# Feed-forward gate and up: high and low activation rows in one 512-column product, halves added on VectorE

**Profiler page.** The page is one execution under the profiler, slowest core; times in us unless marked ns, Lnnn a source line. Parts: engine busy times, 40 slices in busy tenths (PEclk is TensorE's granted clock), DMA queues, the critical chain, the costliest instruction groups (busy, mean ns, idle before and its releaser), DMA issues.

```text
span 1655.6 us, 30055 instructions
## 1 busy us (share of the span) xinstructions
PE 1606.9 (97%) x11794; PEld 1428.9 (86%) x11794; DVE 1166.3 (70%) x1347; ACT 964.4 (58%) x1258; POOL 26.5 (2%) x37
## 2 busy tenths in 40 slices
PE   6999999999989999999999999999999999999998
PEld 6988999899879999899889998998778888888886
DVE  5677767654557666786764545877559888989887
ACT  5666555555555455754454335734557777777775
POOL 0000000000000000110000000200000000000000
PEclk9999999999999999999999999999899999999999
DMA  6535455434415555352255554531439999999994
GB/s 253 184 138 178 178 190 190 178 128 177 155 51 195 186 183 197 132 184 102 70 186 195 186 182 148 186 125 57 153 136 365 350 358 362 358 358 351 355 373 161
DMA packets 48529, 339.15 MB, mean 205 GB/s; under 512 B 5824, under 2 KB 6000, under 8 KB 8496
## 3 DMA queue, kind: packets, MB, share of 16 engines
q1 hardware_dynamic: 46368, 330.94, 54.5%
q0 software_dynamic: 2064, 6.83, 1.4%
HBM read 336.66 MB, written 1.10 MB: 204 GB/s over the span
## 4 chain that ended last, share of the span: by engine, by line
PE 88%; DVE 5%; ACT 4%; issue 1%; DMA 1%; SPq 0%; DVEq 0%; ACTq 0%
PE PS L1670 23%; PE PS L831 19%; PE PS L1571 16%; PE PS L1689 11%; PE PS L1589 8%; PE PS L1220 2%; PE PS L910 1%; DVE MWL L2541 1%; PE PS L1532 1%; ACT MWH L1836 1%; PE PS L1620 1%; ACT HN L1765 1%; DVE ARENA L2924 1%; PE PS L1554 1%; DMA W<-in_weights 1%
## 5 line engine op out<-in xcount | busy, mean ns | idle before, releaser
L3131 DVE TENSOR_TENSOR EWL<-W,EWH 128x2048 fp32r<-128x2048 f32 x144 | 329.2, 2291 | 45.5 <-ACT EWH L2309 45.5
L2309 ACT ACTIVATE EWH<-W 128x2048 fp32r<-128x2048 f32 x144 | 276.2, 1919 | 67.1 <-PE PS L1589 36.9
L1670 PE MATMUL PS<-HTH,WH 128*128 128x256 f32 x1056 | 298.1, 282 | 1.6 <-DVE HTL L2507 1.6
L2536 DVE TENSOR_TENSOR WL<-W,WH 128x2048 fp32r<-128x2048 f32 x99 | 226.6, 2289 | 102.5 <-ACT WH L1818 101.8
L1670 PE MATMUL PS<-HTH,WL 128*128 128x256 f32 x1056 | 296.6, 281 | 0.0
L1670 PE MATMUL PS<-HTL,WH 128*128 128x256 f32 x1056 | 296.5, 281 | 0.0
L2541 DVE TENSOR_TENSOR MWL<-W,MWH 128x1024 fp32r<-128x1024 f32 x138 | 173.0, 1258 | 122.5 <-ACT MWH L1836 120.1
L1836 ACT ACTIVATE MWH<-W 128x1024 fp32r<-128x1024 f32 x138 | 144.6, 1055 | 166.9 <-PE PS L831 166.8
L1818 ACT ACTIVATE WH<-W 128x2048 fp32r<-128x2048 f32 x99 | 189.3, 1915 | 60.2 <-PE PS L1670 32.7
L1670 PEld LDWEIGHTS PS<-HTH,WH 128*128 128x128 f32 x1056 | 198.8, 188 | 4.5 <-issue 2.2
L1670 PEld LDWEIGHTS PS<-HTL,WH 128*128 128x128 f32 x1056 | 199.0, 188 | 1.1
(11 more groups left out here) (344 smaller groups left out, 2803.0 us busy)
## 6 DMA issues: line engine op xcount, KB each, us to landing
W<-in_weights SPq DMA_DIRECT2D x312, 1024.0 KB, 5.2
ARENA<-rows_m POOLq DMA_DIRECT2D x8, 192.0 KB, 5.3
ARENA<-rows_m POOLq DMA_DIRECT2D x2, 768.0 KB, 10.3
CS<-in_consts POOLq DMA_DIRECT2D x3, 403.0 KB, 4.5
X<-in_x SPq DMA_DIRECT2D x2, 512.0 KB, 3.7
out<-X SPq DMA_DIRECT2D x4, 256.0 KB, 2.8
PR<-in_params SPq DMA_DIRECT2D x1, 830.0 KB, 8.7
CS<-in_consts POOLq DMA_DIRECT2D x2, 403.5 KB, 4.6
```

The lines of the kernel that those rows point to most:

```text
L1670: ins = mm(PS[b][:, c * 256:(c + 1) * 256], wt[:, sl, o:o + P], ht[:, kk, :], start=(kk == 0 and n == 0), stop=(kk == KC - 1 and n == 2))
L2309: A(EWH[tile % SPLIT][:, :], tile_ap(w0 + tile), ACT.Copy).then_inc(sem("moe_hi"), 1)
L2536: TT(WL[:, j % SPLIT, :], tile_ap(t), WH[:, j % SPLIT, :].bitcast(F32), SUB).then_inc(lo_done, 2)
L3131: TT(EWL[tile % SPLIT][:, :], tile_ap(w0 + tile), EWH[tile % SPLIT][:, :].bitcast(F32), SUB).then_inc(sem("moe_lo"), 1)
```

**Timings so far.**

| | before |
|---|---|
| median of 3 runs (lowest to highest) | 1657.6 us (1652.64 to 1658.69) |
| the profiled execution: its time / its span | 1657.52 us / 1655.6 us |
| TensorE matmul busy | 1606.9 us (97%) |
| VectorE busy | 1166.3 us (70%) |
| ScalarE busy | 964.4 us (58%) |
| granted TensorE clock, mean | 0.993 of full speed |
| chain that ended last, by engine | PE 88%, DVE 5%, ACT 4%, issue 1%, DMA 1% |
| of it, up products (L1670) / down products (L1689) | 23% / 11% |

**Task.**

```python
# ffn0, ffn1 (d_ff = 2816): u = h @ w_up  (gate and value halves, 2 * 2816 columns)
u = causal_conv3(u, conv_w) + conv_b        # per channel, along the tokens
g, v = split(u)
x = x + (silu(g) * v) @ w_down

# ffn2
x = x + (silu(h @ w_gate) * (h @ w_up)) @ w_down
```

**Patch.** The activations' high and low parts become one tensor HTB with a part axis, so that one matmul with WH as weights streams 512 columns, 256 of HTH and 256 of HTL, into a whole PSUM bank; WL by HTH (256 columns) is added to the bank's first half. Each 128-channel unit of each half now has its own bank (4 to 7), and each bank is used in every group. VectorE copies the second half of a bank to a new tile U in SBUF and adds the first half to it (`joined`); taps, bias and silu read U instead of PSUM. The weight splits are put ahead of the taps on ScalarE and VectorE. The down products are unchanged.

```diff
 TensorE, up
-                            for n, (wt, ht) in enumerate(((WH, HTH), (WH, HTL), (WL, HTH))):
-                                ins = mm(PS[b][:, c * 256:(c + 1) * 256], wt[:, sl, o:o + P], ht[:, kk, :],
-                                         start=(kk == 0 and n == 0), stop=(kk == KC - 1 and n == 2))
-                    ins.then_inc(w_used, 1)
+                            mm(PS[b][:, :], WH[:, sl, o:o + P], HTB[:, :, kk, :], start=(kk == 0), stop=False, skip_group_check=True)
+                            ins = mm(PS[b][:, 0:256], WL[:, sl, o:o + P], HTH[:, kk, :], start=False, stop=(kk == KC - 1),
+                                     skip_group_check=True)
+                        ins.then_inc(w_used if c else sem(name + "_unit"), 1)
 ScalarE, group, conv
                     for half, dst in enumerate((ff.YG, ff.YV)):
-                        if half:
-                            act.wait_ge(w_used, w0 + j + 2 + dt)
+                        split(half + (3 if first else 3 * gs + 2), i)
+                        await_units(half, gs, i)
                         for c in range(2):
-                            ins = A(dst[:, hb, c, :], PS[b + half][:, c * 256:(c + 1) * 256], ACT.Identity, scale=col(2), bias=col(3))
+                            ins = A(dst[:, hb, c, :], ff.U[:, hb, half, c, :], ACT.Identity, scale=col(2), bias=col(3))
                         ins.then_inc(sc, 1)
-                        split(j + 3 + half, i)
 VectorE
+            def joined(half, gs, i, first):
+                for c in range(2):
+                    b = 4 + 2 * half + c
+                    if c:
+                        dve.wait_ge(w_used, w0 + (half if first else 3 * gs - 1 + half) + 1 + 3 * body * i)
+                    else:
+                        dve.wait_ge(sem(name + "_unit"), 2 * gs + half + 1 + 2 * body * i)
+                    dve.tensor_copy(ff.U[:, gs % 2, half, c, :], PS[b][:, 256:512]).then_inc(sem(name + "_lo_half"), 1)
+                    dve.wait_ge(sem(name + "_lo_half"), 4 * gs + 2 * half + c + 1 + 4 * body * i)
+                    TT(ff.U[:, gs % 2, half, c, :], ff.U[:, gs % 2, half, c, :], PS[b][:, 0:256], ADD).then_inc(free[b], 1)
 VectorE, group, conv
                     for half, Y in enumerate((ff.YG, ff.YV)):
+                        joined(half, gs, i, first)
+                        split(j + half, i)
                         dve.wait_ge(sc, 3 * gs + 1 + half + 3 * body * i)
                         for s in (1, 2):
                             ...
-                                ins = STT(Y[:, hb, c, s:256], PS[b + half][:, c * 256:c * 256 + 256 - s], w, Y[:, hb, c, s:256], MUL, ADD)
+                                STT(Y[:, hb, c, s:256], ff.U[:, hb, half, c, 0:256 - s], w, Y[:, hb, c, s:256], MUL, ADD).then_inc(sv, 1)
-                        split(j + 3 + half, i)
 VectorE, group, plain gated unit (ffn2)
-                    split(j + 3, i)
-                    TT(f(ff.GH[:, hb]), f(ff.SG[:, hb]), PS[b + 1][:, :], MUL).then_inc(free[b + 1], 1)
-                    split(j + 4, i)
+                    joined(0, gs, i, first)
+                    split(j, i)
+                    joined(1, gs, i, first)
+                    TT(f(ff.GH[:, hb]), f(ff.SG[:, hb]), f(ff.U[:, hb, 1]), MUL).then_inc(sv, 1)
+                    split(j + 1, i)
```

More of the change, by code:

```diff
@@ L147, in build @@
     HN = nc.alloc_sbuf_tensor("HN", [P, NT, D], F32)
-    HT = nc.alloc_sbuf_tensor("HT", [P, KC, S], F32)
-    ht_at = nc.sbuf_base - 4 * KC * S
-    HTL = nc.alloc_sbuf_tensor("HTL", [P, KC, S], F32R)
+    HTB = nc.alloc_sbuf_tensor("HTB", [P, 2, KC, S], F32R)
+    ht_at = nc.sbuf_base - 4 * 2 * KC * S
     htl_at = nc.sbuf_base - 4 * KC * S
+    HTH, HTL = HTB[:, 0], HTB[:, 1]
     W = nc.alloc_sbuf_tensor("W", [P, RING, KC * TW], F32)
@@ L164, in build @@
     arena_at = nc.sbuf_base - 4 * ARENA_N
-    HTH = nc.alloc_sbuf_tensor_at("HTH", [P, KC, S], F32R, offset=ht_at)
+    HT = nc.alloc_sbuf_tensor_at("HT", [P, KC, S], F32, offset=ht_at)
     MWH = nc.alloc_sbuf_tensor_at("MWH", [P, SPLIT, HALF], F32R, offset=mw_at)
@@ L170, in build @@
     assert 2 * SPLIT * HALF <= (RING - RAW) * KC * TW
-    ff_n = 4 * 2 * 512
+    ff_n = 6 * 2 * 512
     gh_n, wh_n = 2 * 512, SPLIT * KC * TW
@@ L430, in plan_ffn @@
         ffn_k0[n] = list(n_use)
-        for g in range(groups):
-            n_use[4 + 2 * (g % 2)] += 1
-            n_use[5 + 2 * (g % 2)] += 1
+        for b in range(4, 8):
+            n_use[b] += groups
         plan_y(n, BASE[n] + 3 * groups - 1)
@@ L571, in build @@
     ff.YV = a(2 * 512).rearrange("p (b c t) -> p b c t", b=2, c=2)
+    ff.U = a(2 * 1024).rearrange("p (b h c t) -> p b h c t", b=2, h=2, c=2)
     mo = NS()
@@ L1658, in up @@
                     j = half if first else 3 * gs - 1 + half
-                    b, sl = 4 + 2 * (gs % 2) + half, j % SPLIT
+                    sl = j % SPLIT
                     await_split(j, i)
-                    k = k0[b] + gs // 2
-                    if not (isinstance(k, int) and k == 0):
-                        pe.wait_ge(free[b], k + (body // 2) * i)
                     for c in range(2):
+                        b = 4 + 2 * half + c
+                        pe.wait_ge(free[b], k0[b] + gs + body * i)
                         for kk in range(KC):
@@ L2387, in split, with await_units @@
                     hi(name, j, i)
+            def await_units(half, gs, i):
+                for b in (4 + 2 * half, 5 + 2 * half):
+                    act.wait_ge(free[b], k0[b] + gs + 1 + body * i)
             def group(gs, i, first=False):
[L2391 to L2394, removed]
+                hb = gs % 2
                 if kind != "conv":
-                    act.wait_ge(free[b + 1], k0[b + 1] + gs // 2 + dk)
-                    A(f(ff.SG[:, hb]), PS[b][:, :], ACT.Silu).then_inc(free[b], 1)
-                    split(j + 3, i)
-                    split(j + 4, i)
-                    act.wait_ge(free[b + 1], k0[b + 1] + gs // 2 + 1 + dk)
+                    split(0 + (3 if first else 3 * gs + 2), i)
+                    await_units(0, gs, i)
+                    A(f(ff.SG[:, hb]), f(ff.U[:, hb, 0]), ACT.Silu).then_inc(sc, 1)
+                    split(1 + (3 if first else 3 * gs + 2), i)
+                    act.wait_ge(sv, gs + 1 + body * i)
                 else:
                     if gs >= 2:
-                        act.wait_ge(sv, 7 * (gs - 1) + 7 * body * i)
+                        act.wait_ge(sv, 9 * (gs - 1) + 9 * body * i)
                     off = PRM["conv0" if name == "ffn0" else "conv1"][0]
                     for half, dst in enumerate((ff.YG, ff.YV)):
-                        if half:
-                            act.wait_ge(w_used, w0 + j + 2 + dt)
+                        split(half + (3 if first else 3 * gs + 2), i)
+                        await_units(half, gs, i)
                         for c in range(2):
@@ L2411, in group @@
                                 PR[:, bass.ds(8 * body * i + (unit + k), 1)]
-                            ins = A(dst[:, hb, c, :], PS[b + half][:, c * 256:(c + 1) * 256], ACT.Identity, scale=col(2), bias=col(3))
+                            ins = A(dst[:, hb, c, :], ff.U[:, hb, half, c, :], ACT.Identity, scale=col(2), bias=col(3))
                         ins.then_inc(sc, 1)
-                        split(j + 3 + half, i)
-                    act.wait_ge(sv, 7 * gs + 3 + 7 * body * i)
-                    act.wait_ge(free[b], k0[b] + gs // 2 + 1 + dk)
+                    act.wait_ge(sv, 9 * gs + 4 + 9 * body * i)
                     A(f(ff.SG[:, hb]), f(ff.YG[:, hb]), ACT.Silu).then_inc(sc, 1)
-                    act.wait_ge(sv, 7 * (gs + 1) + 7 * body * i)
-                act.wait_ge(w_used, w0 + j + 2 + dt)
+                    act.wait_ge(sv, 9 * (gs + 1) + 9 * body * i)
                 A(GHH[:, hb].rearrange("p c t -> p (c t)"), f(ff.GH[:, hb]), ACT.Copy).then_inc(sem(name + "_gh"), 1)
                 if not first:
-                    split(j + 5, i)
+                    split(3 * gs + 4, i)
             group(0, 0, True)
@@ L3208, in split @@
                     lo(name, j, i)
+            def joined(half, gs, i, first):
+                for c in range(2):
+                    b = 4 + 2 * half + c
+                    if c:
[5 more added lines that the diff above has]
+                    TT(ff.U[:, gs % 2, half, c, :], ff.U[:, gs % 2, half, c, :], PS[b][:, 0:256], ADD).then_inc(free[b], 1)
             def group(gs, i, first=False):
-                hb, b = gs % 2, 4 + 2 * (gs % 2)
-                j = 0 if first else 3 * gs - 1
-                dt, dk = 3 * body * i, (body // 2) * i
+                hb = gs % 2
+                j = 3 if first else 3 * gs + 2
                 if kind != "conv":
-                    split(j + 3, i)
-                    dve.wait_ge(free[b], k0[b] + gs // 2 + 1 + dk)
-                    dve.wait_ge(w_used, w0 + j + 2 + dt)
```

(21 more changed lines are left out.)

**Outcome.** The kernel now needs 0.87% more time.

| | before | after |
|---|---|---|
| median of 5 runs (lowest to highest) | 1658.69 us (1652.64 to 1659.94) | 1669.9 us (1667.74 to 1673.35) |
| after / before, 95% interval | | 1.0087 (1.0071 to 1.0103) |
| span of the profiled execution | 1655.6 us | 1665.9 us |

What follows compares the result with a forecast made beforehand. TensorE was taken to bound the feed-forward groups, with VectorE's round as long in the convolution parts after the change. About 6 us lost there against 2.8 us kept in the plain gated part gave plus 3 us: 1661 us, 1650 to 1673.

Steps and rivals of the forecast that it cites:

- most likely no change: Whole kernel: chances of 0.57 for the same time, 0.13 for faster, 0.30 for slower.
- The gain on TensorE: Dense feed-forward groups: 7.8 ns saved a pair, 32 pairs, 0.25 us a group, 8.3 us at most over 33 groups.
- the plain gated part: Feed-forward part without taps: VectorE has room, so 11 groups keep 0.25 us each, 2.8 us.
- The joins: VectorE, each group: four copies and four additions of 256 columns from PSUM at 416 ns, about 3.4 us with waits.
- VectorE's round: Convolution parts: joins, taps, splits and the product-to-third-split stretch sum to 16.9 us a group against 16.6 for TensorE.
- the second pair of taps: VectorE's round in the convolution parts: taps counted twice at 1.81 us each.
- What the lag costs: Before the last down product of each convolution part: VectorE's lag costs some 3 us, about 6 in all.
- buffers hide some of it: Convolution parts: PSUM and the ring give TensorE a few microseconds of lead over VectorE.
- The price of a longer round: Slower case: if the joins wait longer, one microsecond more a group costs some 20 us.
- The rivals: Follow-up explanations of the loss: banks used in every group, new order of splits, the product itself; no chances given.

**Why the prediction was right in where the time goes and too low in how much.**

The kernel became 0.87% slower (1.0071 to 1.0103), 1669.9 us, where 1661 and most likely no change were forecast. The main cause: in the two feed-forward parts with convolution, VectorE copies and adds the halves of each product (the joins), and that makes its round, the time that its work on one group takes, 16.88 us against 16.58 for TensorE. VectorE is 4.3 us behind TensorE by the second group and with such a round never catches up; at the end of each part TensorE waits some 6.5 us for it and then runs most of the last down tile at half clock. With those joins cut to a single copy each, VectorE was less than 1 us behind from the third group on, and the kernel took 0.9975 of the time before (1651.43 against 1655.58 us) instead of 1.0087.

- The gain on TensorE, forecast as 0.25 us a group from 118 ns for 256 and 229 ns for 512 columns: right. The group went from 16.85 to 16.58 us, and the plain gated part is 2.6 us shorter, where 2.8 was forecast.
- The joins, forecast at 416 ns an operation and 3.4 us a group: right. Copy and addition take 419 and 421 ns, and two units (copy, addition, copy, addition) take 1.58 us (263.45 to 265.03), 3.2 us a group.
- VectorE's round, forecast as 16.9 us: right, 16.88, though that it fits so closely is luck in part: the joins took 0.2 us less than forecast and the second pair of taps 0.2 us more (2.02 us, 272.83 to 274.85, instead of 1.81).
- What the lag costs, forecast as some 3 us in each of the two parts with no sum shown for it: wrong, and this is the step that failed. It is 7.8 and 8.1 us. In the first part, from the trace: the last down tile but one starts 1.8 us earlier than before, counted from the first up product; the last down tile starts 12.28 us after it instead of 5.48, 6.8 us more; and it takes 2.7 us longer. The sum is 7.7 of 7.8 us. (A down tile is the down products of one group.)
- Of this the forecast had no term at all for the clock. Idle for 6.55 us, TensorE came back at 1.2 GHz and ran most of the last down tile at half speed. With products that nobody reads in the idle stretch the clock stayed at 2.4 GHz and the parts were 2.8 and 2.6 us shorter; the kernel stood at 1.0048 of the time before instead of 1.0087.
- The rest, 5.0 and 5.5 us a part against the 3 forecast, is the lag itself, sized too small. The forecast named one source for it, a round 0.3 us longer than TensorE's, and supposed that buffers hide some of it. But most of the lag is there from the start: 4.3 us in the second group, 6.2 us at the most. With the short products given back to TensorE the two rounds were alike (16.85 and 16.88 us) and the lag stayed at 4.2 us from the second group to the last; still TensorE waited 4.8 us in the first part, and the two parts stayed at 193.3 and 193.7 us, against 185.8 and 185.7 before. So the longer round by itself accounts for under 2 us of the wait of 6.55; what it does is keep VectorE from making up its late start. What makes the 4.3 us was not taken apart: VectorE's first join starts 8.5 us after the first up product (149.41 us), behind two weight splits (VectorE's work on the low part of a weight tile). The 1.22 us that VectorE waits for the middle tap in the last group matter little: that wait is there too with the joins cut, where TensorE waits 1.1 us in all.
- The price of a longer round, forecast as some 20 us for one microsecond more a group: right where it could be seen. With the weight splits behind the taps again the round was 2.9 us longer and the kernel took 1728.94 us, 59 us more than the change (one run).
- The rivals: neither the banks that are now used in every group nor the long product shows a cost, since with the joins cut both remain and the clock is 1.00 and the parts are nearly as TensorE needs them (184.1 and 184.6 us, with a wait of 1.1 us in each). The new order of the splits helps, by the same 59 us.

**What to carry to other kernels.**

Before work is moved from a busy engine to one at 70%, add up the other engine's whole round in the stage concerned, its waits on third engines included: here, with 16.9 against 16.6 us a group, VectorE had no room to make up a late start, and the gain on TensorE went into its own wait. So look at the start of the stage too: here VectorE was 4.3 us behind after two groups and 6.1 us at the end. A lag that buffers hide during a stage is paid at its last dependence, and where TensorE stood idle there, for 4.8 to 6.55 us here, the work behind it also ran at half clock; count both. Put independent work, such as the next split, between an operation and the answer of another engine: here that order was worth 2.9 us a group.

**What the runs showed of the hardware.**

After an idle stretch of 6.55 us TensorE's granted clock was 0.50 (327 to 332 us), and after one of 4.8 us, with the short products back, 0.51 in the same window; after 1.1 us, with the joins cut, it stayed at 1.00. At half clock the 512-column matmuls started 0.43 us apart, at full clock 0.23. The Trainium skill, "TensorE: Matmul & The Clock Gate", Part 1, has two states, 1.2 GHz idle and 2.4 GHz busy; the trace agrees, with 0.50 and 1.00.

Making one matmul of 512 columns out of two of 256 with the same weights saved only 8 ns a pair (0.27 us over 32 pairs). That fits with the trace of the kernel before, where the weight loads, 188 ns each, run beside the products: one starts at 199.85 us while the product that started at 199.73 us lasts to 200.01 us.

A VectorE copy of 256 float32 columns from PSUM cost as much as an addition of that size, 419 against 421 ns. For an fp32 addition the Trainium skill, "VectorE: DVE Perf Modes", in its section on the TRN2 errata, gives (N + 151) / 0.96 ns and has checked it at 512 and 2048 columns. At 256 columns that makes 424 ns, an estimate by that page; the trace agrees within 1%, with one operand in PSUM.
